# Handing over the first rows of a mixture-of-experts stage: other buffers for the folded product, rows by bank, another order of the gather

## The chip, the cores and the metric

The kernel runs on one core of one Trainium2 chip, as one program. TensorE (PE in the profile) multiplies matrices into eight PSUM banks of 128 x 512 float32, ScalarE (ACT) and VectorE (DVE) read those banks and write SBUF, GpSimd (POOL) issues the indirect gathers and scatters, and SyncE (SP) issues the weight loads. The metric is the device time of one execution in microseconds (us), as a median of several runs; lower is better.

## The reference

A trunk of two layers on 1024 tokens of 1024 channels, all in float32.

- Layer 0 mixes tokens with a chunked spatial gating unit (SGU), layer 1 with a pooling mixer: `v = h @ w_in`, a centred mean over windows of 2, 4, 8 or 16 tokens minus the token for each of four channel groups, a 256 x 256 map `w_group` for each group, a scale for each channel, and `y @ w_out`.
- After each mixer comes a mixture of experts. A token is normed, a router picks one of 4 expert groups and in it 2 of 8 experts, with weights from softmaxes. Each token then goes to its two experts: `hid = silu(x @ w_gate[e]) * (x @ w_up[e])`, `hid @ w_down[e]`, with 512 hidden channels. The two rows are weighted, summed and added to the token.
- Each mixer and each mixture is preceded by an RMSNorm and followed by a residual add; one RMSNorm closes the trunk.

## The kernel before, in words

**Numbers.** A float32 operand is split in two: ACT copies it rounded (`_hi`), DVE subtracts that from the original (`_lo`), and PE makes three products of the halves for each product wanted (`three`, L612 to L614). A unit of weights is 128 x 1024, so a unit costs ACT one copy (L1009), DVE one subtraction (L1402) and PE six matmuls of 512 columns.

**Items.** The mixture works on items: one expert and up to 128 rows that are routed to it. The first 32 items are the 32 experts in order, and more follow where an expert has over 128 rows. The profile counts 65 gathers of an item's rows in the two layers together. An item has 8 units of gate and up weights (`GU`) and 4 of down weights (`DN`). In a round, PE does the gate and up products of item i (`gate_up`), transposes the rows of item i+1 (`x_transposes`, L842, eight 128 x 128 transposes into banks 4 and 5), does the down product of item i-1 (`down`) and transposes the hidden rows of item i (`h_transposes`, L878). Banks 0 and 1 take gate and up, 2 and 3 the down product, 6 the hidden rows.

**Where an item's rows come from.** DVE computes for each token its place in the experts' lists (`places`, `ranked_slots`, `list_places`), and POOL scatters the tokens' numbers to `lists` in HBM, eight indirect DMAs for each half of the tokens (`list_tokens`, L523). The rows of items 0 and 1 don't wait for that: PE counts them out of one-hot matrices (`first_slots`), DVE turns the counts into row numbers (`first_tokens`), and POOL gathers the rows at once (`gather_rows`, L534) into `xg` and `xg1`. From item 2 on, `gather(i)` waits for a piece of the list that `load_ahead` has fetched (L541), copies it (L549) and gathers the rows. `scale_by` (L558) copies another piece, which holds the weights of the rows that are written back.

**The folded product.** In layer 0, beside the mixture, PE also multiplies the pooling mixer's `w_group` by its `w_out` (`fold`), so that layer 1 needs one product with the result, `folded` in HBM, in place of two. It is made in four groups of 256 rows; a group leaves PE in four banks (`FOLD_BANKS`), ACT copies each bank to a stage in SBUF (`fold_out`) and stores each full stage of 128 x 1024 to HBM (`fold_store`, L1101). Groups 0 and 1 are made between the router and the first item, groups 2 and 3 after the last item. Before the change groups 0 and 1 share the two stages `bv[:, 6144:8192]`, so that group 1 may be copied only when both stores of group 0 have landed (semaphore `fold_stored`, 16 for each store).

**The order of the work.** Each engine takes its instructions in program order and waits at semaphores; no planner is between. The stretch at the change is, in layer 0: the router's logits (L692), `fold` of groups 0 and 1 mixed with the ranks, `x_transposes(0)`, `gate_up(0)`. On ACT, in `moe`, four units of item 0 come first, then the exponentials of the router, then `fold_out` and `fold_store` of group 0, a wait for both stores, `fold_out` and `fold_store` of group 1, and only then `x_split(0)`, which copies banks 4 and 5 for item 0 (its `_lo` half is DVE's `x_split`). `gate_up(0)` waits for both. On SP the loads of item 1 (`item_1`), of item 0's down weights (`load_dn(0, ...)`) and of item 2 (`item_2`) stand in one order. SBUF is shared: `early_raw[4]`, the fifth unit of item 1, is the second of the two stages; `silu_g` lies in the first; `raw[:, 2, :]` is the third down unit of item 0; `gain` holds the norm's gain, which POOL reloads in `load_gain`.

Layer 1 has the same `moe` without the folded product.

Of the kernel before, what the change touches and what calls it, by code (L numbers as in the profile page):

```python
# [62 lines left out]
def encoder_trunk(nc, A, out):  # L63
    ctx = ExitStack()
    with ctx:
# [157 lines left out]
        fold_stage = [bv[:, 6144:7168], bv[:, 7168:8192]] * 2 + [bv[:, n * 1024:(n + 1) * 1024] for n in range(4)]  # L223
        FOLD_LEFT_AT, FOLD_RIGHT_AT = (0, 2, 11, 13), ((4, 5), (6, 7), (8, 9), (10, 15))
        FOLD_BANKS = [[1, 0, 2, 4], [3, 1, 0, 2], [6, 7, 0, 1], [2, 3, 4, 5]]
# [48 lines left out]
        def _(sp):  # L274
# [58 lines left out]
            def moe(L, next_weights):  # L333
# [43 lines left out]
                for j in range(DN - 1 if L == 0 else DN):  # L377
                    load_dn(0, j)
                item_2(range(RING))
                if L == 0:  # L380
                    sp.wait_ge(g.fold_lo, 8)
                    load_dn(0, DN - 1)
                    sp.wait_ge(g.fold_stored, 16 * 4)
                    item_1(range(RING, RING + 1))
                item_2(range(RING, GU))
# [88 lines left out]
        def _(pool):  # L474
# [26 lines left out]
            def moe(L):  # L501
# [41 lines left out]
                def gather(i):  # L543

                    pool.wait_ge(M.x_full, i)
                    waited()
                    pool.wait_ge(M.ahead_g, 16 * (i + 1 - FIRST))
                    waited()
                    nc.gpsimd.tensor_copy(meta_g, ahead_g).then_inc(M.meta_g, 1)  # L549
                    pool.wait_ge(M.meta_g, i + 1 - FIRST)  # L550
                    waited()
                    gather_rows(0, xg, M.gathered)
# [33 lines left out]
                pool.wait_ge(rt.listed, 16 * 2 * TT * L + 16 * 2 * TT)  # L586
                load_ahead(0, ahead_s, M.ahead_s)
                load_ahead(2, ahead_g, M.ahead_g)
                scale_by(0)
                load_gain(2 * L + 2, A["norm_mix_g"][1] if L == 0 else A["final_norm_g"])  # L590
                gather(2)
# [17 lines left out]
        def _(pe):  # L609
# [157 lines left out]
            def moe(L, wait_mixer):  # L767
# [53 lines left out]
                if L == 0:  # L821
                    fold(0, 1, 0, (1,))
                    fold(0, 1, 1)
                    pe.wait_ge(g.fold_lo, 7)
                    for n in range(4):
                        if n:
                            pe.wait_ge(g.fold_out, n)
                        fold(1, n // 2, n % 2, (0,))
# [4 lines left out]
                def x_transposes(i):  # L833
# [9 lines left out]
                    last.then_inc(M.x_full, 1)  # L843

                def gate_up(i, lo_wait, gap, left_hi=x_hi, left_lo=x_lo, ahead_of=()):

                    pe.wait_ge(M.x_lo, 2 * (i + 1))
                    for j in range(GU):
                        for at, work in ahead_of:
                            if at == j:  # L850
                                work()
# [44 lines left out]

                x_transposes(0)
                if L == 0:
                    pe.wait_ge(g.fold_out, 8)
                gate_up(0, lambda j: pe.wait_ge(M.lo, j + 1), DN, ahead_of=((DN, lambda: x_transposes(1)), (DN, table_rows)))  # L900
                pe.wait_ge(M.silu, 1)
                gate_up(1, lambda j: pe.wait_ge(M.lo, ROUND + j + 1), 0, x1_hi, x1_lo, ((1, lambda: h_transposes(0)),))
# [104 lines left out]
        def _(act):  # L1007
# [186 lines left out]
            def moe(L, wait_y, wait_tile):  # L1194
# [19 lines left out]
                def x_split(i, dst=x_hi):  # L1214
                    act.wait_ge(M.x_full, i + 1)
                    for b in range(2):
                        copy(dst[:, 4 * b:4 * b + 4, :].rearrange("p k t -> p (k t)"), bank[4 + b][:, :]) \
                            .then_inc(M.x_hi, 1)

                def silu(i):  # L1220
                    act.wait_ge(M.used, ROUND * i + DN)
                    if L == 0 and isinstance(i, int) and i == 0:
                        act.wait_ge(g.fold_stored, 16 * 4)
# [34 lines left out]
                for c in range(GU):  # L1258
                    if c == RING:
                        exps(L, 1)  # L1260
                        if L == 0:
# [7 lines left out]
                            act.wait_ge(g.fold_stored, 16 * 2)  # L1269
                            for i in range(4):  # L1270
                                fold_out(1, i)
                                if i % 2:
                                    fold_store(2 + i // 2, 3 + i // 2)
                        x_split(0)
# [125 lines left out]
        def _(dve):  # L1400
# [298 lines left out]
            def moe(L):  # L1699
# [25 lines left out]
                unit(0, 1).then_inc(M.lo, 1)  # L1725
                places(L, 1)
                ranked_slots(L, 1)
                list_places(L, 1)
                for i in range(FIRST):
                    first_tokens(L, i)  # L1730
                weights(L, 1)
                if L == 0:
# [291 lines left out]
```

## Time and profile before

| what | value |
|---|---|
| time, median of 3 runs | 2100.59 us (2098.88 to 2103.7) |
| the profiled execution | 2105.99 us, span from first to last instruction 2104.3 us |
| granted TensorE clock over the span | 0.978 of full speed |
| busy share: PE, DVE, ACT, POOL | 96%, 75%, 65%, 17% |
| DMA | 560.15 MB, mean 266 GB/s |
| layer 0, first items | about 600 to 670 us of the span |
| layer 1, first items | about 1455 to 1518 us of the span |

A row of a timeline gives the start in us from the span's start, the duration in us, the engine, the line of the kernel, the operation, out<-in, how many instructions were merged (x), and in brackets the idle time of the engine just before, with what ended it ("issue" where the profile shows nothing that was waited for). The granted clock is 1.00 at 2.4 GHz and 0.50 at 1.2 GHz; a stretch between them has had both. A line of matmuls of 512 columns starts one every 0.23 us at the higher level and every 0.43 us at the lower.

### The profile page before, as it was taken

To read this page: it belongs to the slowest core of one execution; us is meant where nothing else is said; L and a number is where in the kernel's file an instruction comes from. 1 tells how busy PE (TensorE), PEld (TensorE's weight loads), DVE (VectorE), ACT (ScalarE), POOL (GpSimd) and SP (SyncE) were. 2 spreads that over 40 slices of the span, in tenths; PEclk is the share of its full clock that TensorE was granted. 3 is DMA by queue.
4 is the path that set the end of the run, shared out by engine and by line. 5 is a ranking of instruction groups with operands and counts; after the bars stand their busy time and mean duration, and the time that the engine had idled before them with its cause. 6 is when DMAs were issued, how large, how long until landed. Compare 5 with 4: busy or idle time off the path is not lost.

```text
span 2104.3 us, 32285 instructions
## 1 busy us (share of the span) xinstructions
PE 2025.5 (96%) x9566; PEld 1677.7 (80%) x9566; DVE 1568.2 (75%) x1878; ACT 1363.9 (65%) x1744; POOL 360.9 (17%) x439
## 2 busy tenths in 40 slices
PE   7999999999998999999999989998799999999996
PEld 6888778888876888888888868887588888888883
DVE  4334453335567999999999986767799999999995
ACT  3442244433446888888888874325588888888884
POOL 1000000000022222222222200001322222222220
PEclk9999999999989999999999999998799999999998
DMA  7332223333459999999999984233989999999996
GB/s 285 94 96 79 82 62 119 97 97 110 150 159 296 344 380 378 387 387 377 375 379 388 389 326 166 94 150 128 266 329 375 381 382 379 375 380 389 391 370 257
DMA packets 166952, 560.15 MB, mean 266 GB/s; under 512 B 31552, under 2 KB 32800, under 8 KB 164848
## 3 DMA queue, kind: packets, MB, share of 16 engines
q1 hardware_dynamic: 138960, 510.72, 65.2%
q0 software_dynamic: 25488, 39.57, 5.4%
q10 hardware_dynamic: 2448, 9.14, 1.1%
q8 instruction: 32, 0.52, 0.1%
q14 instruction: 24, 0.20, 0.0%
HBM read 541.94 MB, written 51.97 MB: 282 GB/s over the span
## 4 chain that ended last, share of the span: by engine, by line
PE 88%; DVE 5%; DMA 4%; ACT 1%; issue 1%; POOL 1%; SPq 0%; another core or an unknown queue 0%; POOLq 0%; ACTq 0%; DVEq 0%
PE bank L612 27%; PE bank L614 27%; PE bank L613 27%; PE bank L842 3%; PE bank L692 1%; PE bank L878 1%; DMA sbias<-y_rows 1%; DVE big L1410 1%; PE bank L681 1%; DVE big L1660 1%; DVE bank L1656 1%; DMA lists<-payload,place 1%; PE bank L731 1%; DMA folded<-big 1%; PE bank L626 0%
## 5 line engine op out<-in xcount | busy, mean ns | idle before, releaser
L612 PE MATMUL bank<-w_hi,a_hi 128*128 128x512 f32 x1944 | 773.4, 398 | 14.0 <-issue 11.0
L614 PE MATMUL bank<-w_hi,a_lo 128*128 128x512 f32 x1944 | 761.3, 392 | 0.0
L613 PE MATMUL bank<-w_lo,a_hi 128*128 128x512 f32 x1944 | 758.6, 390 | 0.0
L1402 DVE TENSOR_TENSOR w_lo<-raw,w_hi 128x1024 fp32r<-128x1024 f32 x372 | 454.7, 1225 | 348.8 <-ACT w_hi L1009 323.7
L1009 ACT ACTIVATE w_hi<-raw 128x1024 fp32r<-128x1024 f32 x372 | 392.8, 1060 | 452.7 <-PE bank L614 436.8
L1402 DVE TENSOR_TENSOR w_lo<-big,w_hi 128x1024 fp32r<-128x1024 f32 x530 | 620.8, 1220 | 30.9 <-ACT w_hi L1009 24.7
L1009 ACT ACTIVATE w_hi<-big 128x1024 fp32r<-128x1024 f32 x530 | 549.4, 1063 | 111.6 <-PE bank L614 92.4
L612 PEld LDWEIGHTS bank<-w_hi,a_hi 128*128 128x128 f32 x1944 | 367.3, 189 | 87.3 <-issue 14.6
L614 PEld LDWEIGHTS bank<-w_hi,a_lo 128*128 128x128 f32 x1944 | 366.2, 188 | 79.3
L613 PEld LDWEIGHTS bank<-w_lo,a_hi 128*128 128x128 f32 x1944 | 367.2, 189 | 73.1
L1402 DVE TENSOR_TENSOR a_lo<-bank,a_hi 128x512 fp32r<-128x512 f32 x227 | 147.6, 684 | 47.0 <-ACT a_hi L1009 40.3
L612 PE MATMUL bank<-a_hi,w_hi 128*128 128x512 f32 x384 | 149.6, 390 | 0.0
L614 PE MATMUL bank<-a_hi,w_lo 128*128 128x512 f32 x384 | 149.4, 389 | 0.0
L613 PE MATMUL bank<-a_lo,w_hi 128*128 128x512 f32 x384 | 149.4, 389 | 0.0
L1009 ACT ACTIVATE a_hi<-bank 128x512 fp32r<-128x512 f32 x227 | 125.2, 595 | 30.9 <-PE bank L842 18.6
L565 POOL DMA_INDIRECT y_rows<-big,metas x65 | 66.2, 1019 | 327.8 <-ACT big L1232 308.1
L612 PE MATMUL bank<-w_hi,y_hi 128*128 128x512 f32 x256 | 102.0, 398 | 4.9 <-DVE big L1660 2.6
L614 PE MATMUL bank<-w_hi,y_lo 128*128 128x512 f32 x256 | 100.6, 393 | 0.0
L613 PE MATMUL bank<-w_lo,y_hi 128*128 128x512 f32 x256 | 100.6, 393 | 0.0
L549 POOL COPY metas<-cols 128x4 int32<-128x4 int32 x61 | 65.5, 1074 | 153.9 <-PE bank L842 151.6
L558 POOL COPY metas<-cols 128x4 int32<-128x4 int32 x63 | 39.4, 625 | 295.1 <-DMA cols<-lists 295.1
L842 PEld LDWEIGHTS bank<-cf,big 128*128 128x128 f32 x520 | 72.6, 206 | 16.0 <-DMA big<-normed,metas 11.2
(199 smaller groups left out, 1746.8 us busy)
## 6 DMA issues: line engine op xcount, KB each, us to landing
big<-in_w_gate SPq DMA_DIRECT2D x260, 512.0 KB, 5.5
big<-in_w_up SPq DMA_DIRECT2D x254, 512.0 KB, 5.6
raw<-in_w_down SPq DMA_DIRECT2D x244, 512.0 KB, 5.5
raw<-in_a_w_in SPq DMA_DIRECT2D x64, 512.0 KB, 3.9
raw<-in_a_w_out SPq DMA_DIRECT2D x32, 512.0 KB, 3.3
big<-y_rows SPq DMA_DIRECT2D x12, 1024.0 KB, 7.4
big<-in_w_down SPq DMA_DIRECT2D x16, 512.0 KB, 11.4
raw<-in_b_w_in SPq DMA_DIRECT2D x16, 512.0 KB, 5.3
```

What stands on the lines that cost most here:

```text
L549: nc.gpsimd.tensor_copy(meta_g, ahead_g).then_inc(M.meta_g, 1)
L558: nc.gpsimd.tensor_copy(meta_s, ahead_s).then_inc(M.meta_s, 1)
L565: pool.indirect_dma_start(out=y_rows[L][:, :], out_offset=bass.IndirectOffsetOnAxis(ap=meta[:, 1:2], axis=0), in_=rows.rearrange("p n f -> ...
L612: pe.matmul(dst, left_hi, right_hi, start=first, stop=False)
L613: pe.matmul(dst, left_hi, right_lo, start=False, stop=False)
L614: return pe.matmul(dst, left_lo, right_hi, start=False, stop=last)
L681: last = pe.transpose(bank[b + k // 4][:, k % 4 * P:(k % 4 + 1) * P], x_res[:, t, k * P:(k + 1) * P], ident)
L692: last = pe.matmul(bank[b][:, 0:LGC], xt[L][t][:, k * P:(k + 1) * P], router[:, k, :], start=k == 0, stop=k == KC - 1)
L731: last = pe.matmul(bank[c % nb][:, t * P:(t + 1) * P], v_all[:, t, c * P:(c + 1) * P], w_s[:, c * P * HEADS // SGU, :], start=True, stop=True)
L842: last = pe.transpose(bank[4 + k // 4][:, k % 4 * P:(k % 4 + 1) * P], rows[:, k // 2, k % 2, :], ident)
L1009: return nc.scalar.activation(dst, src, ACT.Copy)
L1402: return nc.vector.tensor_tensor(dst, src, f32(hi), ALU.subtract)
```

## The change

The late half of the folded product (group 1) gets stages of its own, `gain` and `raw[:, 2, :]`, and its second bank is 7 in place of 1 (the four are 3, 7, 1, 2). On ACT, `x_split(0)` moves ahead of group 1's four copies; the wait for group 0's two stores stands behind these copies, in front of group 1's two stores. PE no longer waits for all eight copies before `gate_up(0)`, but for four before it, for seven before its fifth unit, and for the eighth before `x_transposes(2)`. On SP the third down unit of item 0 is loaded last of this stretch, behind the store of all four stages, and all eight units of item 2 stand behind the wait for the first two stores. POOL waits for all four stores before it reloads `gain`.

In both layers: the transposes of an item's rows raise their semaphore once for each bank, ACT's `x_split` and PE's `gate_up` wait for one bank at a time (PE for the first bank before its first unit, for the second before its third); `h_transposes(0)` stands before the third unit of `gate_up(1)`, not the second; DVE does `first_tokens` before `list_places`, and the first unit's subtraction after `weights`; POOL fetches item 2's list piece first and gathers item 2 before `scale_by(0)` and the reload of `gain`.

```diff
-        fold_stage = [bv[:, 6144:7168], bv[:, 7168:8192]] * 2 + [bv[:, n * 1024:(n + 1) * 1024] for n in range(4)]
+        fold_stage = [bv[:, 6144:7168], bv[:, 7168:8192], gain[:, :], raw[:, 2, :]] + [bv[:, n * 1024:(n + 1) * 1024] for n in range(4)]
-        FOLD_BANKS = [[1, 0, 2, 4], [3, 1, 0, 2], [6, 7, 0, 1], [2, 3, 4, 5]]
+        FOLD_BANKS = [[1, 0, 2, 4], [3, 7, 1, 2], [6, 7, 0, 1], [2, 3, 4, 5]]
...
SP, moe:
-                for j in range(DN - 1 if L == 0 else DN):
+                for j in range(DN - 2 if L == 0 else DN):
                     load_dn(0, j)
-                item_2(range(RING))
                 if L == 0:
                     sp.wait_ge(g.fold_lo, 8)
                     load_dn(0, DN - 1)
+                    sp.wait_ge(g.fold_stored, 16 * 2)
+                    item_1(range(RING, RING + 1))
+                item_2(range(GU))
+                if L == 0:
                     sp.wait_ge(g.fold_stored, 16 * 4)
-                    item_1(range(RING, RING + 1))
-                item_2(range(RING, GU))
+                    load_dn(0, DN - 2)
...
POOL, moe:
-                    pool.wait_ge(M.x_full, i)
+                    pool.wait_ge(M.x_full, 2 * i)
...
+                load_ahead(2, ahead_g, M.ahead_g)
                 load_ahead(0, ahead_s, M.ahead_s)
-                load_ahead(2, ahead_g, M.ahead_g)
+                gather(2)
                 scale_by(0)
+                if L == 0:
+                    pool.wait_ge(g.fold_stored, 16 * 4)
                 load_gain(2 * L + 2, A["norm_mix_g"][1] if L == 0 else A["final_norm_g"])
-                gather(2)
...
PE, moe:
                     pe.wait_ge(g.fold_lo, 7)
+                    pe.wait_ge(g.fold_out, 3)
                     for n in range(4):
-                        if n:
-                            pe.wait_ge(g.fold_out, n)
+                        if n == 1:
+                            pe.wait_ge(rt.first, FIRST)
                         fold(1, n // 2, n % 2, (0,))
...
-                    last.then_inc(M.x_full, 1)
+                        if k % 4 == 3:
+                            last.then_inc(M.x_full, 1)
...
-                    pe.wait_ge(M.x_lo, 2 * (i + 1))
                     for j in range(GU):
+                        if j in (0, 2):
+                            pe.wait_ge(M.x_lo, 2 * i + (1 if j == 0 else 2))
...
-                if L == 0:
-                    pe.wait_ge(g.fold_out, 8)
-                gate_up(0, lambda j: pe.wait_ge(M.lo, j + 1), DN, ahead_of=((DN, lambda: x_transposes(1)), (DN, table_rows)))
+                evicted(4)
+                gate_up(0, lambda j: pe.wait_ge(M.lo, j + 1), DN,
+                        ahead_of=((DN, lambda: evicted(7)), (DN, lambda: x_transposes(1)), (DN, table_rows)))
                 pe.wait_ge(M.silu, 1)
-                gate_up(1, lambda j: pe.wait_ge(M.lo, ROUND + j + 1), 0, x1_hi, x1_lo, ((1, lambda: h_transposes(0)),))
+                gate_up(1, lambda j: pe.wait_ge(M.lo, ROUND + j + 1), 0, x1_hi, x1_lo, ((2, lambda: h_transposes(0)),))
+                evicted(8)
                 x_transposes(2)
...
ACT, moe:
-                    act.wait_ge(M.x_full, i + 1)
                     for b in range(2):
+                        act.wait_ge(M.x_full, 2 * i + b + 1)
...
-                        act.wait_ge(g.fold_stored, 16 * 4)
+                        act.wait_ge(g.fold_stored, 16 * 2)
...
                             fold_right_hi(1, 1)
-                            act.wait_ge(g.fold_stored, 16 * 2)
+                        x_split(0)
+                        if L == 0:
+                            act.wait_ge(g.hn, HT * (n1 + 1))
                             for i in range(4):
                                 fold_out(1, i)
-                                if i % 2:
-                                    fold_store(2 + i // 2, 3 + i // 2)
-                        x_split(0)
+                            act.wait_ge(g.fold_stored, 16 * 2)
+                            for i in (2, 3):
+                                fold_store(i, i + 1)
...
DVE, moe:
-                unit(0, 1).then_inc(M.lo, 1)
                 places(L, 1)
                 ranked_slots(L, 1)
-                list_places(L, 1)
                 for i in range(FIRST):
                     first_tokens(L, i)
+                list_places(L, 1)
                 weights(L, 1)
+                unit(0, 1).then_inc(M.lo, 1)
```

## Rows read from the trace of the kernel before

**Rows 1.** Waits of PE, 595 to 1600 us: us in total, times, longest.

```profile
PE bank L612 <- issue: 11.5, 3, 9.0
```

**Rows 2.** Timeline of PE, layer 0, first items.

```profile
633.18 1.11 PE L842 MATMUL bank<-cf,big 128*128 128x128 f32 x8
643.29 0.77 PE L612 MATMUL bank<-w_hi,a_hi 128*128 128x512 f32 x1 [9.00 <-issue]
...
647.67 0.39 PE L613 MATMUL bank<-w_lo,a_hi 128*128 128x512 f32 x1
...
650.90 1.11 PE L842 MATMUL bank<-cf,big 128*128 128x128 f32 x8
...
660.26 0.66 PE L878 MATMUL bank<-cf,big 128*128 128x128 f32 x4 [1.04 <-DVE big L1774]
...
670.33 1.11 PE L842 MATMUL bank<-cf,big 128*128 128x128 f32 x8
```

**Rows 3.** Stretches: PE, PEld, DVE, ACT, POOL busy (instructions), PEclk, DMA share, GB/s.

```profile
640.00:650.00 10.00, 6.71 (x21) 5.36 (x22) 6.50 (x19) 4.29 (x7) 1.17 (x2) 0.62 0.96 236
...
700.00:720.00 20.00, 20.00 (x95) 16.67 (x94) 18.86 (x19) 17.30 (x22) 5.25 (x6) 1.00 1.02 393
```

**Rows 4.** Timeline of ACT, layer 0, first items.

```profile
638.29 1.08 ACT L1009 ACTIVATE big<-bank 128x512 f32<-128x512 f32 x2 [9.29 <-DMA folded<-big]
...
641.27 1.08 ACT L1009 ACTIVATE a_hi<-bank 128x512 fp32r<-128x512 f32 x2 [0.40 <-ACT big L1009]
...
653.23 1.28 ACT L1224 ACT_TABLE_LOAD   x1
...
655.02 4.00 ACT L1009 ACTIVATE w_hi<-big 128x1024 fp32r<-128x1024 f32 x4
```

**Rows 5.** The chain that ended last, 590 to 680 us: start, us, what.

```profile
627.57 10.70 DMA folded<-big
```

**Rows 6.** Timeline of DVE, layer 0, first items.

```profile
643.22 0.38 DVE L1740 MEMSET sbias<- 128x384 f32 x1
...
647.38 1.23 DVE L1402 TENSOR_TENSOR w_lo<-big,w_hi 128x1024 fp32r<-128x1024 f32 x1 [0.27 <-ACT w_hi L1009]
```

**Rows 7.** Timeline of POOL, layer 0, from the last list scatter on.

```profile
637.47 0.96 POOL L523 DMA_INDIRECT lists<-payload,place  x1 [0.30 <-issue]
647.90 1.17 POOL L541 DMA_DIRECT2D cols<-lists  x2 [9.46 <-DMA lists<-payload,place]
652.98 0.63 POOL L558 COPY metas<-cols 128x4 int32<-128x4 int32 x1 [3.92 <-DMA cols<-lists]
654.21 0.54 POOL L481 DMA_DIRECT2D gain<-in_norm_mix_g  x1 [0.59 <-POOL metas L558]
...
655.82 1.07 POOL L534 DMA_INDIRECT big<-normed,metas  x1 [0.88 <-POOL metas L549]
```

**Rows 8.** The page's DMA issues: count, KB each, median us to landing.

```profile
raw<-in_w_down SPq DMA_DIRECT2D x244, 512.0 KB, 5.5
```

**Rows 9.** Timeline of PE, layer 1, first items.

```profile
1484.70 1.98 PE L842 MATMUL bank<-cf,big 128*128 128x128 f32 x8 [9.07 <-DMA big<-normed,metas]
1488.69 0.80 PE L612 MATMUL bank<-w_hi,a_hi 128*128 128x512 f32 x1 [2.01 <-issue]
...
1518.02 1.22 PE L842 MATMUL bank<-cf,big 128*128 128x128 f32 x8 [1.65 <-DMA big<-normed,metas]
```

**Rows 10.** Timeline of DVE, layer 1, around the places.

```profile
1471.31 1.22 DVE L1402 TENSOR_TENSOR w_lo<-big,w_hi 128x1024 fp32r<-128x1024 f32 x1
...
1475.07 0.47 DVE L1557 TENSOR_REDUCE vbias<-vbias 128x4 f32<-128x128 f32 x2
```

**Rows 11.** Timeline of POOL, layer 1, gathers and list pieces.

```profile
1476.89 1.05 POOL L534 DMA_INDIRECT big<-normed,metas  x1 [2.26 <-DVE metas L1454]
...
1501.83 1.17 POOL L541 DMA_DIRECT2D cols<-lists  x2 [11.37 <-DMA lists<-payload,place]
...
1510.58 1.17 POOL L534 DMA_INDIRECT big<-normed,metas  x1 [0.87 <-POOL metas L549]
```

More of the change, by code:

```diff
@@ L895, in table_rows, with evicted @@
                     last.then_inc(rt.row_full, 1)
+                def evicted(count):
+                    if L == 0:
+                        pe.wait_ge(g.fold_out, count)
                 x_transposes(0)
-                if L == 0:
-                    pe.wait_ge(g.fold_out, 8)
-                gate_up(0, lambda j: pe.wait_ge(M.lo, j + 1), DN, ahead_of=((DN, lambda: x_transposes(1)), (DN, table_rows)))
+                evicted(4)
+                gate_up(0, lambda j: pe.wait_ge(M.lo, j + 1), DN,
+                        ahead_of=((DN, lambda: evicted(7)), (DN, lambda: x_transposes(1)), (DN, table_rows)))
                 pe.wait_ge(M.silu, 1)
-                gate_up(1, lambda j: pe.wait_ge(M.lo, ROUND + j + 1), 0, x1_hi, x1_lo, ((1, lambda: h_transposes(0)),))
+                gate_up(1, lambda j: pe.wait_ge(M.lo, ROUND + j + 1), 0, x1_hi, x1_lo, ((2, lambda: h_transposes(0)),))
+                evicted(8)
                 x_transposes(2)
@@ L1268, in moe @@
                             fold_right_hi(1, 1)
-                            act.wait_ge(g.fold_stored, 16 * 2)
+                        x_split(0)
+                        if L == 0:
+                            act.wait_ge(g.hn, HT * (n1 + 1))
                             for i in range(4):
                                 fold_out(1, i)
-                                if i % 2:
-                                    fold_store(2 + i // 2, 3 + i // 2)
-                        x_split(0)
+                            act.wait_ge(g.fold_stored, 16 * 2)
+                            for i in (2, 3):
+                                fold_store(i, i + 1)
                     unit(c, 1, c - 3 if c >= RING else None, DN if c == GU - 1 else 0)
```

## The prediction, made before the changed kernel ran

> **What bounds the kernel now.** Read the waits of PE first [rows 1]: the longest is 9.00 us, and PE's timeline puts it between the transposes of item 0's rows and its first matmul, from 634.29 (633.18 + 1.11) to 643.29 [rows 2]. Outside such places PE is full: 95 instructions in 20.00 us, all of them busy, in a stretch of later rounds [rows 3]. So time saved at the hole stays saved, provided nothing after it was waiting for something else. The releaser is named "issue", which says nothing, so read ACT next: it waits 9.29 us, until 638.29, for the store of the folded product, then copies and stores group 1, and takes item 0's rows only at 641.27 [rows 4]. The chain of waits agrees: the second store of group 0 left at 627.57 and took 10.70 us [rows 5]. Last read the clock: in 640 to 650 the mean granted is 0.62 [rows 3]; matmuls after the hole run at the lower level (1.2 GHz) and reach the higher (2.4 GHz) by 647.67 [rows 2]. Layer 1 has no store here; there PE waits for gathered rows, 9.07 us before 1484.70 and 1.65 before 1518.02 [rows 9].
>
> **Layer 0, the start.** The fold's matmuls and the gather of item 0 stay where they are, so the transposes still start at 633.18. The first bank is done after four of the eight, at about 633.8. ACT is free since before the wait; it copies the bank in 0.54 (1.08 / 2 [rows 4]) from 634.0, DVE subtracts it in some 0.65, and PE starts at about 635.35. The check on this: before, from ACT's first copy to PE's first matmul it was 643.29 - 641.27 = 2.02 for two banks. That is 7.9 us gained. PE's pause falls to about 1 us. A pause of 1.04 before 660.26 is followed by matmuls at full rate, so I let the clock stay up: the first four units took 650.90 - 643.29 = 7.61, and 24 matmuls at 0.228 (from 647.67 to 650.90, 14 of them) take 5.48. That is 2.1 more, and the transposes of item 1 start at 640.8, 10.1 ahead. If the clock drops, these 2.1 us are the price.
>
> **Layer 0, what is late next on ACT and DVE.** Before, PE was so slow that ACT waited for it. Now ACT does four group 1 copies (2.2 us, from 635.1 to 637.3), waits for the two stores (638.29 at the latest, as there are fewer loads beside them), issues two stores (about 0.75), and copies units 4 to 7 (4.00 [rows 4]) to 642.0 to 643.1. The split of item 1's rows, 1.07, the table load of 1.28, the silu, 0.6, and the next unit's 1.0 bring it to 646 to 647, and DVE's 1.23 after it [rows 6] to 647.3 to 648.4. DVE's table work (643.22 to 647.1 [rows 6]) then lies at 635.9 to 639.8, under PE's first units. PE would end `gate_up(0)` at 647.5. So between 0 and 0.9 us go back here: queued behind ACT's new place for the store wait are these units, and 638.29 is what decides. Moving `h_transposes(0)` one unit later removes the 1.04 wait before 660.26, but leaves only two units, 2.7, to cover ACT's copy and the fifth unit (0.6 + 1.06 + 1.23 and hand-overs, 3.2): about 0.5 net. `x_transposes(2)` comes to 659.7 to 660.6 against 670.33 [rows 2].
>
> **Layer 0, item 2's rows.** This was not waited for before; it may be now. The gather left at 655.82 [rows 7]. Gone from in front of it: the copy of 0.63, the gap of 0.59 and the issue of 0.54, 1.76 together. It then leaves at 654.1 if the lists land as before, after a wait of 9.46 behind the last scatter [rows 7]. Whether they do is not in the trace: four 512 KB loads of item 2 move from before 634 to behind the two stores. If they then compete fully, the wait is what layer 1 shows for the same eight scatters, 11.37 [rows 11], and the gather leaves at 656.0; if the lull helps as much the other way, at 651 to 652. I take 653. A gather needs 1518.02 - 1510.58 = 7.4 us to PE [rows 9, 11], so the rows are there at 660.4 (658.4 to 663.4). Both ends are close to PE's own arrival; I take 661.1 for it, 9.2 us of gain, with 6.9 and 10.6 as ends.
>
> **Layer 0, the rest.** POOL's added wait (before it reloads `gain`) has item 3's gather queued behind it, which waits for `x_transposes(2)` anyway; SP's (before the third down unit) has item 1's down loads behind it, which are used a round later. I cost both at nothing while the stores land in time; the first rival has the price if they don't.
>
> **Layer 1.** DVE no longer does a subtraction of 1.22 [rows 10] before the places; part of it hid PE's rank matmuls, so between 0 and 1.1, I take 0.4. `list_places` (0.47 and its second step) leaves the path of the first gather: 0.5. So the gather of 1476.89 [rows 11] goes some 0.9 sooner. By bank: half the transposes (1.0 at the lower clock), a copy of 0.54 and a subtraction of 0.65 put the first matmul 2.4 behind the transposes' start, against 1488.69 - 1484.70 = 3.99 [rows 9]: 1.5. With 0.5 for `h_transposes`, PE reaches `x_transposes(2)` 2.9 sooner, but that was waiting already: what counts is item 2's gather. It gains the 0.9 at the head of POOL's queue and the 1.76 of the same steps as in layer 0, less what a slower copy of the list piece may take (up to 0.9). I take 2.2, between 1.2 and 3.2.
>
> **The sum.** 9.2 + 2.2 = 11.4 us. The profiled execution took 2105.99, of which 2104.3 are span; it would take 2094.6. It lies 5.4 over the median of the runs, 2100.59, so the median goes to 2089.2.
>
> **Rivals.** (1) The burst makes a transfer late, and layer 0 keeps 3 to 6 us. The third down unit now waits for all four stores. ACT issues the last two at about 638.5; with 10.70 each [rows 5] they have landed by 649.5, and a load takes 5.5 [rows 8]: 655, where ACT needs it at about 662.5 (two units and the transposes after 661.1, less copy and subtraction). But nine loads and both stores, 5.8 MB, at the 393 GB/s of [rows 3], take 14.7 us from 637.5, so the stores may not land before 652 to 657; beyond 657 PE waits, and at 661 there are 4 us lost. The same burst can hold the lists, as above. Together, gain 4 to 8.5. The Trainium skill has a rule that speaks for this case (DMA: Bandwidth & Descriptors, Queues, rings and completion order): a DMA's semaphore increment lands only after all earlier writes of the same DMA engine, those of other queues too. By that rule the stores' count would come near the end of the burst, and the store of 10.70 us [rows 5], for 512 KB that 393 GB/s would move in 1.3, agrees with it. (2) The hole moves instead of closing: ACT's wait for the first two stores, now in front of units 4 to 7, and item 2's gather each eat what the early split gives. For no change at all the gather must land at 670; the lists would have to keep POOL waiting 18 us. Against: the longer of the two such waits is 11.37 [rows 11]. (3) On the other side: both per-bank waits stand in every round, on ACT and PE, in all 65 items of the two layers. If one costs PE 0.175 us a round, 11.4 is gone; at one matmul's slot, 0.23, it is 15 us, and the kernel takes 2104. Against: a round has a wait at each of its 12 units and the profile shows 95 instructions in 20 us without an idle one [rows 3]. (4) More than said: all lower ends fall away, 10.6 and 3.2, 13.8 in all.
>
> **How the numbers follow.** My forecast, gain 8.5 to 13, has a chance of 0.54; (1) 0.24, time 2092 to 2096.6; (2) 0.10, about 2100; (3) 0.05; (4) 0.07, about 2086.8. A difference of 0.2%, 4.2 us, is what a measurement of this kernel can tell from none. Faster by more: forecast, (4) and nearly all of (1): 0.84. Slower: 0.05. Same: 0.11. The range takes in the forecast, (1) and (4): 2085.5 to 2097.
>
> **What would show it.** PE's first `gate_up` matmul some 2.2 us after the start of item 0's transposes (10.1 before), at a granted clock of 1.00 in 640 to 650, and ACT's copy of item 0's rows ahead of group 1's. The four loads of item 2 after the store. At `x_transposes(2)` of layer 0: a wait for the gather of 0 to 2 us. If it is over 3, or a wait of ACT for the third down unit appears, (1) holds. In layer 1 the first matmul comes 2.4 us behind its transposes in place of 4.0, and `x_transposes(2)` still waits for its gather. Rounds of over 17.9 us would show (3).

## The result, and the profile after

The changed kernel takes 2097.28 us against 2101.75 of the kernel before (medians of 18 runs each on one chip): ratio 0.9982, 95% interval 0.9975 to 0.9988, a gain of 2.5 to 5.3 us. On two other chips, beside experiments, the ratio was 0.9964 (0.9953 to 0.9975) and 0.9969 (0.9959 to 0.9980), 4 to 10 us. So it is faster, by a third to two thirds of the 11.4 us that were forecast (3.8 to 7.6 by the three ratios); 2097.28 lies just over the range's end of 2097.0. Medians and ratios leave out two disturbed runs of `third_down_early`, which took 2916.5 and 5270.48 us.

The hole of [rows 1, 2] is closed. Timeline of PE after, layer 0 (lines have moved: matmuls L616 to L618, transposes of rows L847, of hidden rows L885, of the residual L685):

```profile
597.09 1.03 PE L685 MATMUL bank<-cf,x_res 128*128 128x128 f32 x8
...
628.66 1.11 PE L847 MATMUL bank<-cf,big 128*128 128x128 f32 x8
630.75 0.47 PE L616 MATMUL bank<-w_hi,a_hi 128*128 128x512 f32 x1 [0.98 <-issue]
636.32 1.11 PE L847 MATMUL bank<-cf,big 128*128 128x128 f32 x8
645.84 0.60 PE L885 MATMUL bank<-cf,big 128*128 128x128 f32 x4
660.04 1.95 PE L847 MATMUL bank<-cf,big 128*128 128x128 f32 x8 [4.98 <-DMA big<-normed,metas]
```

The pause of 9.00 is 0.98, the one before `h_transposes(0)` is gone, and in their place stands a wait of 4.98 at `x_transposes(2)`, where before there was none. The eight transposes behind it take 1.95 in place of 1.11. The windows show the same (columns as in [rows 3]):

```profile
640.00:650.00 10.00, 9.85 (x46) 7.82 (x45) 9.01 (x13) 7.96 (x10) 1.16 (x2) 1.00 1.04 317
650.00:660.00 10.00, 5.07 (x23) 3.85 (x21) 6.69 (x7) 5.36 (x6) 2.81 (x5) 0.98 1.03 402
660.00:670.00 10.00, 9.96 (x44) 8.46 (x45) 6.75 (x8) 5.95 (x8) 1.82 (x3) 0.85 1.00 373
```

The granted clock in 640 to 650 is 1.00 (0.62 before); behind the new wait it is 0.85 in 660 to 670, so both levels were granted there. ACT's timeline, against [rows 4]:

```profile
629.33 1.08 ACT L1022 ACTIVATE a_hi<-bank 128x512 fp32r<-128x512 f32 x2 [4.85 <-PE bank L847]
630.30 1.10 ACT L1022 ACTIVATE gain<-bank 128x512 f32<-128x512 f32 x2
...
631.48 0.35 ACTq L1114 DMA_DIRECT2D folded<-gain  x1
...
657.17 2.00 ACT L1022 ACTIVATE w_hi<-raw 128x1024 fp32r<-128x1024 f32 x2 [3.67 <-DMA raw<-in_w_down]
```

Item 0's rows come ahead of group 1's copies, the store of `gain` leaves without a wait for the first two stores that the profile shows, and 25 us later ACT waits for the third down unit. What decides is POOL's list, against [rows 7] (list scatters L525, fetch of the list L543, gather L536):

```profile
634.25 0.96 POOL L525 DMA_INDIRECT lists<-payload,place  x1 [0.30 <-issue]
646.25 1.16 POOL L543 DMA_DIRECT2D cols<-lists  x2 [11.04 <-DMA lists<-payload,place]
651.28 0.32 POOL L551 COPY metas<-cols 128x4 int32<-128x4 int32 x1 [3.87 <-DMA cols<-lists]
652.47 1.15 POOL L536 DMA_INDIRECT big<-normed,metas  x1 [0.88 <-DMA cols<-lists]
```

The chain that ended last goes through these steps alone until PE has the rows (start, us, what):

```profile
634.25 11.70 DMA lists<-payload,place
646.25 4.86 DMA cols<-lists
...
652.47 7.44 DMA big<-normed,metas
660.04 1.95 PE bank L847 x8
```

Layer 1, PE and then POOL, against [rows 9, 11]:

```profile
1446.73 1.04 PE L685 MATMUL bank<-cf,x_res 128*128 128x128 f32 x8
...
1476.72 1.98 PE L847 MATMUL bank<-cf,big 128*128 128x128 f32 x8 [7.46 <-DMA big<-normed,metas]
1479.26 0.79 PE L616 MATMUL bank<-w_hi,a_hi 128*128 128x512 f32 x1 [0.56 <-DVE a_lo L1417]
...
1509.74 1.98 PE L847 MATMUL bank<-cf,big 128*128 128x128 f32 x8 [4.73 <-DMA big<-normed,metas]
...
1469.93 1.06 POOL L536 DMA_INDIRECT big<-normed,metas  x1 [3.31 <-DVE metas L1469]
...
1494.94 1.17 POOL L543 DMA_DIRECT2D cols<-lists  x2 [10.77 <-DMA lists<-payload,place]
...
1502.39 1.14 POOL L536 DMA_INDIRECT big<-normed,metas  x1 [0.87 <-DMA cols<-lists]
```

The first matmul comes 2.54 behind its transposes (3.99 before), and all of that is waited away 30 us later: the wait of 1.65 has become 4.73.

**A ruler.** To compare executions I count from the first transposes of the residual rows in the layer's stretch (PE, L681 before, L685 after): 598.34 and 1453.84 before, 597.09 and 1446.73 after. "Rows" is the start of `x_transposes(2)` on that count, as a difference to before: in layer 0 62.95 (660.04 - 597.09) against 71.99, -9.04. "Behind" is what is added or saved from there to POOL's gathers of later rounds, whole rounds left out. In layer 1 it is read from one gather each, of the kernel before and of after:

```profile
1646.17 1.05 POOL L534 DMA_INDIRECT big<-normed,metas  x1 [0.88 <-POOL metas L549]
```

```profile
1621.50 1.07 POOL L536 DMA_INDIRECT big<-normed,metas  x1 [0.89 <-POOL metas L551]
1639.30 1.05 POOL L536 DMA_INDIRECT big<-normed,metas  x1 [0.88 <-POOL metas L551]
```

1646.17 - 1518.02 = 128.15, 1639.30 - 1509.74 = 129.56, so 1.41. The last two rows are one round, 17.80. The measure of before is one execution in all of these differences.

| kernel | us, before on the same chip | ratio (interval) | layer 0 rows, behind | layer 1 rows, behind |
|---|---|---|---|---|
| changed | 2097.28, 2101.75 | 0.9982 (0.9975-0.9988) | -9.04, +1.43 | -1.17, +1.41 |
| after_again | 2096.09, 2102.59 | 0.9964 (0.9953-0.9975) | -9.42, +2.31 | -1.80, +1.58 |
| after_third | 2100.73, 2106.78 | 0.9969 (0.9959-0.9980) | -9.00, +1.78 | +1.15, +1.90 |
| free_rows | 2092.61, 2106.94 | 0.9935 (0.9917-0.9952) | -10.12, +4.11 | -5.51, -0.11 |
| down_first | 2097.07, 2106.94 | 0.9956 (0.9938-0.9973) | -5.27 in all | -2.38 in all |
| loads_behind_lists | 2093.33, 2106.94 | 0.9934 (0.9915-0.9953) | -9.95, +4.06 | -4.23, +0.02 |
| filled_wait | 2098.51, 2106.94 | 0.9960 (0.9948-0.9973) | -6.73, +0.11 | +0.52, 0.00 |
| pool_order_before | 2102.43, 2102.59 | 0.9998 (0.9986-1.0011) | -5.15, +2.44 | +2.26, +1.57 |
| pool_order_alone | 2102.85, 2106.78 | 0.9984 (0.9976-0.9993) | +0.38, 0.00 | -0.77, +0.01 |
| rows_together | 2101.64, 2106.78 | 0.9971 (0.9960-0.9981) | -6.59, +1.44 | +1.71, +1.56 |
| third_down_early | 2091.95, 2102.59 | 0.9949 (0.9931-0.9968) | not read | not read |
| third_down_early_again | 2095.98, 2106.78 | 0.9953 (0.9935-0.9971) | -9.98, +0.10 | +0.51, +2.13 |
| third_down_and_lists_first | 2086.23, 2102.59 | 0.9926 (0.9904-0.9948) | -13.47, +0.10 | -6.64, -0.10 |

### The profile page after: what moved, and what is told of

Same layout as the page of the kernel before. It is cut to its first block, busy times and chain, and to the rows that moved or that the text cites. A ratio compares the mean times of both kernels' runs of the same rounds, so it can differ in the third digit from the quotient of the medians.

```text
span 2097.1 us, 32415 instructions
## 1 busy us (share of the span) xinstructions
PE 2023.1 (96%) x9566; PEld 1675.6 (80%) x9566; DVE 1567.8 (75%) x1878; ACT 1362.6 (65%) x1744; POOL 356.6 (17%) x439
## 4 chain that ended last, share of the span: by engine, by line
PE 87%; DVE 5%; DMA 4%; ACT 1%; POOL 1%; issue 1%; SPq 0%; POOLq 0%; DVEq 0%; ACTq 0%
PE bank L616 27%; PE bank L618 27%; PE bank L617 26%; PE bank L847 3%; PE bank L696 2%; PE bank L885 1%; DVE big L1425 1%; DMA lists<-payload,place 1%; POOL lists L525 1%; DMA big<-normed,metas 1%; PE bank L685 1%; DVE big L1675 1%; DVE bank L1671 1%; PE bank L735 1%; DMA big<-y_rows 1%
## 5 line engine op out<-in xcount | busy, mean ns | idle before, releaser
L616 PE MATMUL bank<-w_hi,a_hi 128*128 128x512 f32 x1944 | 773.0, 398 | 4.8 <-DVE a_lo L1417 2.8
L618 PE MATMUL bank<-w_hi,a_lo 128*128 128x512 f32 x1944 | 760.4, 391 | 0.0
L616 PEld LDWEIGHTS bank<-w_hi,a_hi 128*128 128x128 f32 x1944 | 367.1, 189 | 78.7 <-issue 4.2
L618 PEld LDWEIGHTS bank<-w_hi,a_lo 128*128 128x128 f32 x1944 | 365.7, 188 | 79.2
L616 PE MATMUL bank<-a_hi,w_hi 128*128 128x512 f32 x384 | 150.3, 392 | 0.0
L618 PE MATMUL bank<-a_hi,w_lo 128*128 128x512 f32 x384 | 150.1, 391 | 0.0
L616 PE MATMUL bank<-w_hi,y_hi 128*128 128x512 f32 x256 | 100.8, 394 | 6.1 <-DVE big L1675 4.7
L618 PE MATMUL bank<-w_hi,y_lo 128*128 128x512 f32 x256 | 99.7, 389 | 0.0
L551 POOL COPY metas<-cols 128x4 int32<-128x4 int32 x61 | 65.0, 1066 | 157.7 <-PE bank L847 134.6
L847 PEld LDWEIGHTS bank<-cf,big 128*128 128x128 f32 x520 | 73.6, 206 | 22.8 <-DMA big<-normed,metas 12.7
L847 PE MATMUL bank<-cf,big 128*128 128x128 f32 x520 | 74.6, 288 | 17.2 <-DMA big<-normed,metas 17.2
```

Of the source, the lines that this page charges most:

```text
L616: pe.matmul(dst, left_hi, right_hi, start=first, stop=False)
L618: return pe.matmul(dst, left_lo, right_hi, start=False, stop=last)
L847: last = pe.transpose(bank[4 + k // 4][:, k % 4 * P:(k % 4 + 1) * P], rows[:, k // 2, k % 2, :], ident)
```

## The experiments

Theory 1: item 2's rows, by way of the lists, decide in both layers, and the pause they cause lowers the clock. Theory 2, the prediction's first rival: in layer 0 a late transfer decides, the third down unit.

**free_rows.** Item 2 takes item 1's rows, gathered as soon as the buffer is free: the lists are off the path (item 2's result is then of other rows).

```diff
                 list_tokens(1)
+                pool.wait_ge(M.x_full, 4)
+                waited()
+                gather_rows(1, xg, M.gathered)
                 pool.wait_ge(rt.listed, 16 * 2 * TT * L + 16 * 2 * TT)
...
-                gather(2)
```

> The changed kernel, but item 2 of each layer gathers the rows of item 1 (numbers that are in SBUF already), right after its buffer is free, and so not behind the lists; item 2's products are of other rows. Theory (the list chain holds x_transposes(2), 4.98 us of waiting in layer 0 and 4.73 in layer 1, and the clock falls in the wait, some 1.5 each): both waits go to 0 and the time falls by 10 to 12 us from the changed kernel's 2097.3, to about 2086. Rival (the third down unit, which ACT got at 657.2, holds layer 0 just behind the gather): layer 0 gains under 2, layer 1 about 6, time about 2089 to 2090.

Layer 1: no wait, and the rows 5.51 sooner than before.

```profile
1505.54 1.11 PE L856 MATMUL bank<-cf,big 128*128 128x128 f32 x8
```

Layer 0 wins nothing over the changed kernel. ACT waits for the fifth unit of item 1 and then for the third down unit; PE, behind it, waits 2.60 and 2.19:

```profile
650.30 1.06 ACT L1031 ACTIVATE w_hi<-big 128x1024 fp32r<-128x1024 f32 x1 [2.35 <-DMA big<-in_w_up]
...
663.55 2.00 ACT L1031 ACTIVATE w_hi<-raw 128x1024 fp32r<-128x1024 f32 x2 [5.11 <-DMA raw<-in_w_down]
```

So theory 1 holds in layer 1; in layer 0 theory 2 stands right behind it, hidden in the changed kernel by the longer wait for rows. By its ratio the time is 13.7 us below before, 6 to 10 more than the changed kernel gains; the rival's 7 to 8 lie in this, the theory's 10 to 12 at its end.

**down_first.** `x_transposes(2)` goes behind three units of `down(0)`, so that PE has work while the rows come.

```diff
-                x_transposes(2)
-                down(0, lambda j: ...)
+                down(0, lambda j: ..., ahead_of=((3, lambda: x_transposes(2)),))
```

> The changed kernel with x_transposes(2) put ahead of the fourth unit of down(0), not ahead of the first. Theory (PE idles for the gather only, and down(0) does not need it): three units, 4.1 us, move into the wait of 4.98 and 4.73 us, and the clock stays up, 1.5 us: 4.5 to 5.5 us a layer, time about 2087 to 2088. Rival (the split of item 2's rows, about 2 us of ACT and DVE, is now in the open before gate_up(2)): 2 to 3 us a layer, time about 2092.

In layer 0 `down(0)` itself meets the third down unit (ACT waits 6.50 for it, PE 4.59), in layer 1 a wait of 1.73 is left. Behind the moved transposes PE waits a further 1.08 for DVE in both layers, which is the rival's cost. Filling the wait pays in layer 1 alone; layer 0 comes to -5.27, less than the changed kernel's -7.6, and the 4.5 to 5.5 us a layer that were expected come in neither.

**loads_behind_lists.** SP issues item 2's gate and up units only when the lists have landed.

```diff
+                sp.wait_ge(rt.listed, 16 * 2 * TT * (L + 1))
                 item_2(range(GU))
```

> The changed kernel, with SP's loads of item 2 behind the landing of the lists, in both layers. Theory (the bulk loads hold up the list scatter's landing, 11.0 and 10.8 us after its last issue): that wait of POOL falls to 4 to 6, x_transposes(2) waits under 1 us, time about 2088. Rival (the small writes of the scatter take that long by themselves): POOL's wait stays above 9 and the time at 2097, or above it if item 2's weights come late.

The waits at `x_transposes(2)` fall to 0.40 and 0.63. POOL's wait for the lists, on which the two sides differ, is 9.24 in layer 0 and 8.39 in layer 1:

```profile
645.47 1.16 POOL L544 DMA_DIRECT2D cols<-lists  x2 [9.24 <-DMA lists<-payload,place]
...
1493.55 1.17 POOL L544 DMA_DIRECT2D cols<-lists  x2 [8.39 <-DMA lists<-payload,place]
```

Neither is within the 4 to 6 of the theory, and the changed kernel has 9.25 to 11.30 in layer 0 and 10.28 to 12.95 in layer 1 over three executions. So only layer 1 shows a shorter wait; its rows come 3.06 sooner than after, and it is 4.2 ahead of before. In layer 0 the rows come only 0.91 sooner; the wait is short because PE is 3.67 later. ACT's two stores of group 1 leave at 638.09, when the first two have landed (SP, which waits for the same count, goes on at 638.08), the units behind them are late, and PE waits 1.47 and 1.01 for DVE. Behind that, PE waits for the third down unit, as SP has it behind item 2's loads:

```profile
660.74 1.20 PE L848 MATMUL bank<-cf,big 128*128 128x128 f32 x8 [0.40 <-DMA big<-normed,metas]
667.50 0.50 PE L617 MATMUL bank<-w_hi,a_hi 128*128 128x512 f32 x1 [2.80 <-DVE w_lo L1418]
```

**filled_wait.** 19 more matmuls, whose result nothing uses, stand before `x_transposes(2)` in both layers, to keep the clock up.

```diff
+                pe.wait_ge(rt.table, L + 1)
+                for _ in range(19):
+                    pe.matmul(bank[7][:, :], x1_hi[:, 0, :], a_hi[:, 3, :], start=True, stop=True)
                 x_transposes(2)
```

> The changed kernel with 19 added matmuls of 512 columns into an unused bank, about 4.4 us, where PE waits before x_transposes(2); nothing else moves. Theory (the wait of nearly 5 us lets the clock fall, and this costs each layer about 1.5 us behind it): x_transposes(2) starts at the same time, the clock stays at 1.00 behind it, time 2 to 3 us under the changed kernel's. Rival (the clock is not what makes the stretch behind the wait slow): no gain, or a loss of the part of the filler that lies past the gather.

```profile
663.14 1.23 PE L847 MATMUL bank<-cf,big 128*128 128x128 f32 x8 [1.38 <-DMA big<-normed,metas]
...
1511.39 1.23 PE L847 MATMUL bank<-cf,big 128*128 128x128 f32 x8 [1.68 <-DMA big<-normed,metas]
```

The eight transposes take 1.23, and "behind" falls from 1.4 to 0.11 and 0.00: that much is the clock's. The ratio, 0.9960, lies within the intervals of two of the changed kernel's three, so the 2 to 3 us that were expected don't show. In this execution the lists landed later (POOL waits 12.66 and 12.65 for them); whether the filler has a part in that isn't settled.

**after_again, after_third.** The changed kernel on the two chips of the kernels below.

> The changed kernel once more, as the measure for the three kernels beside it. Both theories: the same 4 to 5 us below before. If the two traces agree, x_transposes(2) waits again for the gather of item 2's rows, 4.5 to 5.5 us in layer 0 and 4.2 to 5.2 in layer 1, and ACT again waits 3 to 4.5 for the third down unit in layer 0.

> The changed kernel as the measure on this chip: 4 to 8 us below before, with waits of 4.5 to 6.5 us at x_transposes(2) in both layers.

Rows come at -9.42 and -9.00 in layer 0, at -1.80 and +1.15 in layer 1: layer 0 repeats within 0.4, layer 1 within 3. Two waits at `x_transposes(2)` lie over what was expected: 6.09 in `after_again`, layer 0 (4.5 to 5.5), and 7.05 in `after_third`, layer 1 (4.5 to 6.5). ACT waits 4.12 and 6.66 for the third down unit.

**pool_order_before.** The changed kernel with POOL's old order behind the list wait.

```diff
-                load_ahead(2, ahead_g, M.ahead_g)
                 load_ahead(0, ahead_s, M.ahead_s)
-                gather(2)
+                load_ahead(2, ahead_g, M.ahead_g)
                 scale_by(0)
...
+                gather(2)
```

> POOL's instructions behind the list wait stand in the order of the kernel before: the column list of the first scatter ahead, then item 2's, then the copy (scale_by), the load of gain, and only then the gather. Theory 1 (the chain of lists and gather decides in both layers): the gather leaves 1.1 to 1.8 later in each layer, the wait at x_transposes(2) grows by as much, and the kernel takes 2.2 to 3.6 us more than the changed one. Theory 2 (in layer 0 a transfer decides, the third down unit): layer 1 alone grows, 1.1 to 1.8, and ACT's wait for the third down unit in layer 0 shrinks by what the gather is later. Where the moved gather were worth nothing, neither wait grows.

```profile
648.14 1.17 POOL L543 DMA_DIRECT2D cols<-lists  x2 [11.37 <-DMA lists<-payload,place]
652.79 1.09 POOL L560 COPY metas<-cols 128x4 int32<-128x4 int32 x1 [3.48 <-DMA cols<-lists]
654.54 0.54 POOL L483 DMA_DIRECT2D gain<-in_norm_mix_g  x1 [0.66 <-POOL metas L560]
...
657.03 1.16 POOL L536 DMA_INDIRECT big<-normed,metas  x1 [0.88 <-POOL metas L551]
```

From the landed lists to the gather it is 8.89 here (657.03 - 648.14), 6.22 to 7.16 in three executions of the changed kernel; in layer 1 10.62 against 7.45 to 7.97. Both rows come later, by 4 and by 3.4 us against the changed kernel's first execution, and the ratio is 0.9998: the hole is closed and nothing is won. That is the outcome of the prediction's second rival. The loss against the changed kernel on this chip, 6.3 us by the medians, is about twice the 2.2 to 3.6 that were expected; the order has 1.7 to 2.7 of it in layer 0 and 2.7 to 3.2 in layer 1, in place of 1.1 to 1.8 a layer.

**pool_order_alone.** The same five lines the other way round, in the kernel before.

> The kernel before with one part of the change, POOL's new order: item 2's column list first, its copy and its gather ahead of scale_by and of the load of gain. Theory: it pays only where that gather is waited for. Layer 0 of the kernel before does not wait for it, so nothing there; in layer 1 the wait of 1.65 us goes: 1 to 2.5 us less than before in all. Rival (the 6 us that pool_order_before lost against the changed kernel are this order's own worth, whatever stands ahead of it): 4 to 7 us less than before.

```profile
1508.50 1.35 POOL L534 DMA_INDIRECT big<-normed,metas  x1 [0.87 <-DMA cols<-lists]
...
1516.12 1.23 PE L842 MATMUL bank<-cf,big 128*128 128x128 f32 x8 [0.49 <-DMA big<-normed,metas]
```

Layer 0 gains nothing, layer 1 loses its wait but 0.49, and its rows come 0.77 sooner. The time, 1.5 to 5.1 us less, doesn't decide: its lower end fits the theory's 1 to 2.5, its upper end the rival's 4 to 7. The traces do, for layer 0: the order is worth nothing there in the kernel before and 1.7 to 2.7 us in the changed one, as closing the hole makes the gather the bound. By the times, the change without this order is worth 0.4 us, this order alone 3.4 and both 3.8 to 7.6; whether the whole is more than its parts they don't show.

**rows_together.** The hand-over by bank undone.

```diff
-                        if j in (0, 2):
-                            pe.wait_ge(M.x_lo, 2 * i + (1 if j == 0 else 2))
+                        if j == 0:
+                            pe.wait_ge(M.x_lo, 2 * i + 2)
...
-                        act.wait_ge(M.x_full, 2 * i + b + 1)
+                        act.wait_ge(M.x_full, 2 * i + 2)
```

> The rows of an item are handed over together again: ACT's copies wait for all eight transposes, PE's first matmul for both subtractions. Theory (item 2's rows decide in both layers, so an earlier PE only waits longer): PE's first matmul comes 1.2 to 1.8 later in both layers (in layer 1 some 4.0 behind the transposes' start in place of 2.5), the wait at x_transposes(2) shrinks by as much, and the time stays within 1.5 us of the changed kernel's. Rival (what PE gains ahead of that wait stays gained, as the prediction's layer 1 has it with 1.5): 2.4 to 3.6 us slower than the changed kernel.

```profile
662.65 1.95 PE L847 MATMUL bank<-cf,big 128*128 128x128 f32 x8 [2.53 <-DMA big<-normed,metas]
...
1481.39 0.80 PE L616 MATMUL bank<-w_hi,a_hi 128*128 128x512 f32 x1 [2.01 <-DVE a_lo L1417]
```

In layer 1 the first matmul is again 3.99 behind its transposes (1481.39 - 1477.40), in layer 0 3.16 in place of 2.09. There the first four units also take 7.14 in place of 5.57, part of them at the lower clock, and the wait for rows is 2.5 shorter. The ratio is the changed kernel's on this chip, 0.9971 against 0.9969, and the medians are 0.9 us apart, though in this profiled execution the rows came 2.5 and 2.9 later than in the changed kernel's first one. So what PE gains ahead of a wait for rows is given back there; the 2.4 to 3.6 us of the rival don't show.

**third_down_early, third_down_early_again.** SP loads the third down unit ahead of item 2's units.

```diff
-                item_2(range(GU))
                 if L == 0:
                     sp.wait_ge(g.fold_stored, 16 * 4)
                     load_dn(0, DN - 2)
+                item_2(range(GU))
```

> SP loads the third down unit, behind its wait for all four stores, ahead of item 2's gate and up units instead of behind them. Theory 2 (the unit is late because it stands behind item 2's loads on SP): ACT's wait for it in layer 0, 3.7 in the changed kernel, is gone; the wait at x_transposes(2), 4.98, shrinks too, as item 2's loads no longer run beside the list scatters (to 1 to 3.5). Gain of layer 0 over before 7.6 to 9.5; layer 1 as in the changed kernel. Theory 1 (the lists alone decide): the wait at x_transposes(2) of layer 0 stays at 4.5 to 5.5 and the time within 1 us of the changed kernel's.

> As third_down_early, whose profiled execution ran at a clock of 0.651 throughout and shows no stretch that can be read. Wanted is the wait at x_transposes(2) and ACT's wait for the third down unit in layer 0. Theory 2 (that unit stands behind item 2's loads): both shrink, to 1 to 3.5 and to under 1; time 2 to 4 us below the changed kernel. Theory 1 (lists alone): x_transposes(2) waits 4.5 to 6.5 as in the changed kernel, and the time is within 1 us of it.

```profile
646.80 0.33 SPq L345 DMA_DIRECT2D raw<-in_w_down  x1
```

```profile
644.37 1.17 POOL L543 DMA_DIRECT2D cols<-lists  x2 [11.30 <-DMA lists<-payload,place]
...
658.23 1.20 PE L847 MATMUL bank<-cf,big 128*128 128x128 f32 x8 [3.08 <-DMA big<-normed,metas]
```

ACT no longer waits for the unit, the wait for rows is 3.08, and the clock stays up behind it: -9.88 in layer 0. On the two chips the time is 4.1 and 4.75 below the changed kernel's, over the 2 to 4 that were expected. The load waits for the four stores, and left at 646.80 although none of item 2's units was under way: the stores were late without the burst. So the unit leaves no sooner (50.58 on the ruler, 50.77 in the changed kernel); without the four units just ahead of it, it lands in 3.9 us in place of 9.3. The lists were not helped: POOL waits 11.30 for them, 11.04 in the changed kernel. The wait for rows is shorter by 0.94 of earlier rows (the list's fetch is quicker, the gather slower), and for the rest because PE, held 1.62 by the fifth unit of item 1, comes later.

**third_down_and_lists_first.** Both together.

```diff
-                item_2(range(GU))
                 if L == 0:
...
+                sp.wait_ge(rt.listed, 16 * 2 * TT * (L + 1))
+                item_2(range(GU))
```

> As third_down_early, and SP issues item 2's gate and up units only when the lists have landed, in both layers. loads_behind_lists had 13.6 us less than before and still a wait of 6.36 on ACT for the third down unit in layer 0. Both theories together: that wait is gone, x_transposes(2) waits under 1 us in both layers, 15 to 17.5 us less than before (layer 0 7.5 to 9, layer 1 4 to 6). If the third down unit is not what held layer 0 there, the time stays at 13 to 14 us below before and another wait, of item 2's own units, stands in its place.

```profile
642.38 1.16 POOL L544 DMA_DIRECT2D cols<-lists  x2 [9.07 <-DMA lists<-payload,place]
...
654.97 1.20 PE L848 MATMUL bank<-cf,big 128*128 128x128 f32 x8 [1.74 <-DMA big<-normed,metas]
...
1480.53 1.17 POOL L544 DMA_DIRECT2D cols<-lists  x2 [5.13 <-DMA lists<-payload,place]
```

By the medians 16.4 us less than before, as expected, and 9.9 less than the changed kernel on the same chip: the fastest version. The wait in layer 0 is 1.74, not under 1, and layer 0 gains more than was expected, 13.4 against 7.5 to 9: the lists land after 9.07, and from there to the gather it is 3.42 (6.22 in the changed kernel). Layer 1 doesn't wait for rows at all and gains 6.7. Its first gather leaves as in the others (23.25 on the ruler, 22.6 to 23.7 there); what differs is the wait for the lists, 5.13. With the same order of loads in layer 1 `loads_behind_lists` has 8.39, so some 3 us of that wait vary from one execution to the next.

## Why the prediction was wrong in amount

- **The start of layer 0: right.** The first matmul comes 2.09 behind the transposes (2.2 said), the clock is 1.00, and item 1's transposes follow item 0's after 7.66 (7.62 said).
- **What comes ahead and on ACT: better than said.** "The transposes still start at 633.18", that is 34.84 on the ruler, failed: they start at 31.57, 30.04 and 31.16 in three executions of the changed kernel. In `pool_order_alone`, whose code up to there is that of before, it is 33.16. But in `rows_together`, whose code up to there is the changed kernel's, they start at 33.82. The start goes with the granted clock of the fold's matmuls ahead of it, in 620 to 630: 0.64 before, 0.83 in `pool_order_alone`, 0.76 in `rows_together`, 1.00 in the three. So the runs don't show how much of this an edit brings and how much is the luck of the execution. The first gather leaves at 23.86 in place of 25.83. ACT's wait for the first two stores, "until 638.29", did not occur in the profiled execution; in `loads_behind_lists` it did. So PE was ready for `x_transposes(2)` at 57.97 (655.06), where 661.1 was forecast, 62.76: 4.8 sooner.
- **Item 2's rows: right in time, by two errors that cancel, and the bound.** The gather was put at 54.66 (653) and left at 55.38; the rows came at 62.95, said 62.06. That the lists would land 1.1 sooner after their last scatter than before's 9.46 failed (11.04, 9.25 and 11.30 in three executions); the last scatter itself left 1.97 sooner (37.16 in place of 39.13), which was not forecast. The start of `x_transposes(2)` is 9.04 ahead, forecast 9.2. What the prediction called "close to PE's own arrival" was 5 us from it.
- **The first step that failed: no price for that pause.** The prediction weighed the clock at the hole alone and let PE wait 0 to 2 us here. PE waited 4.98, and the lower clock behind it took 1.43 of the 9.04 back (2.31 and 1.78 in the repeats); with filler it took 0.11.
- **The second, and the larger miss: layer 1's 2.2.** It came to a gain of 1.17, a gain of 1.80 and a loss of 1.15 at the rows, and to a further loss of 1.4 to 1.9 behind them: from 0.2 less to 3.1 more than before in all. The 0.9 at the head of POOL's queue doesn't show (first gather at 23.20, 22.96, 23.20; before 23.05), and the POOL steps gave 0.8 to 1.3 of 1.76 (7.45 to 7.97 against 8.75, landed lists to gather). The term that the sum has at no change is the lists' landing: POOL waits 10.77, 10.28 and 12.95 for them, 11.37 before, and a spread of 2.7 us is more than the whole gain. That the hand-over by bank would not count there was said, and `rows_together` agrees.
- **The sum.** 9.2 + 2.2 against 9.04 - 1.43 + 1.17 - 1.41 = 7.4 in the profiled pair, whose spans differ by 7.2. By the timed runs of three chips it is 3.8, 7.6 and 6.5 (the ratios' shortfall times the time before). On the first chip the profiled execution of before, 2105.99, is as long as the longest of the 18 runs (2106.0), so the pair shows more than the medians, which are 4.5 apart.
- **The rivals.** The first was the nearest in amount, with gains of 4 to 8.5, and both of its signs came: a wait for rows over 3 (4.98) and a wait of ACT for the third down unit (3.67). Its mechanism holds in part. The unit is late, but PE waits longer for rows, so the unit costs PE nothing there. In free_rows and loads_behind_lists, where PE waits less or not at all for rows, layer 0 loses 4.1 behind them, with waits of PE for that unit of 2.19 and 2.80. That the burst of item 2's loads makes the stores or layer 0's lists late is not borne out: without it the load that waits for the stores still left at 646.80, and POOL waited 11.30. In layer 1 the lists' wait is shorter without those loads, 8.39 and 5.13. The second is what the change would be without POOL's order. The third is refuted: a round is 17.80 before and after.

## What to carry to other kernels

Before a hole is closed, write down for the place where the two paths next meet when each arrives on its own: the gain ends at the later one, here a list scattered, fetched back and gathered, 26 us behind its last scatter. Two arrivals that a forecast puts close together deserve both prices, the wait and the clock behind it. When the path is a chain of small transfers, try the large loads behind it, and the one load that is needed soon ahead of them: here that made the gain 16.4 us, by the medians, in place of 6.5 on the same chip.

## What the runs showed of the hardware

A list scatter moves 128 rows of 16 bytes, yet the last one takes 11.70 us to land, and POOL waits 9.25 to 12.95 us for them in the six stretches of the changed kernel. While the lists drain, the DMA engines are as busy as in a steady stretch, at half the rate (columns as above, layer 1 and later rounds of the changed kernel):

```profile
1480.00:1490.00 10.00, 10.00 (x47) 8.21 (x46) 9.33 (x22) 6.63 (x8) 3.26 (x4) 0.89 0.99 188
```

```profile
780.00:870.00 90.00, 90.00 (x426) 75.18 (x425) 84.22 (x82) 77.73 (x92) 24.75 (x30) 1.00 0.99 382
```

Large transfers beside them land at about the same time. DMA issues of the changed kernel, 625 to 660 (KB each, median us to landing):

```profile
folded<-gain ACTq DMA_DIRECT2D x1, 512.0 KB, 14.1
folded<-raw ACTq DMA_DIRECT2D x1, 512.0 KB, 15.1
```

The two stores land at about 645.6 and 647.5 (issued at 631.48 and 632.41), the lists by 646.25. The Trainium skill has the rule for it (DMA: Bandwidth & Descriptors, Queues, rings and completion order): the increment of a semaphore lands only behind all earlier writes of the same DMA engine, other queues' included. The trace agrees, with the lists in the part that the prediction gave to the burst: without item 2's loads the two stores still take 13.9 and 15.7 us (third_down_early_again). The runs don't separate this order of completion from a plain sharing of engines that are busy throughout.

The length of a pause alone didn't tell what became of the clock: behind 3.08 (third_down_early_again) the eight transposes took 1.20, behind 2.53 (rows_together) 1.95.
